# Dilated attention moved from behind its projection into the tasks of the next one

**Profiler page.** The page is one execution under the profiler, slowest core; times in us unless marked ns, Lnnn a source line. Parts: engine busy times, 40 slices in busy tenths (PEclk is TensorE's granted clock), DMA queues, the critical chain, the costliest instruction groups (busy, mean ns, idle before and its releaser), DMA issues.

```text
span 3560.2 us, 46061 instructions
## 1 busy us (share of the span) xinstructions
PE 3407.3 (96%) x18322; PEld 2906.5 (82%) x18322; DVE 2273.2 (64%) x2230; ACT 1390.6 (39%) x1088; POOL 277.1 (8%) x125
## 2 busy tenths in 40 slices
PE   8999899999999999899999999979999999999999
PEld 7888788888888888688888888868788788788887
DVE  5653667888874466557888874467666556545664
ACT  5542443333333345443333333335533333343433
POOL 0400100111110000000111110000000001000000
PEclk9998999999999999999999999999999999999999
DMA  5543255555555544155555555544445435435544
GB/s 211 189 173 141 85 185 184 179 187 178 187 183 218 190 159 169 55 191 184 181 188 178 187 182 213 196 154 154 165 176 178 152 130 177 166 108 187 198 170 176
DMA packets 86233, 610.80 MB, mean 172 GB/s; under 512 B 9569, under 2 KB 10721, under 8 KB 12898
## 3 DMA queue, kind: packets, MB, share of 16 engines
q1 hardware_dynamic: 81792, 589.34, 46.4%
q10 hardware_dynamic: 4322, 19.73, 1.4%
HBM read 606.93 MB, written 2.10 MB: 171 GB/s over the span
## 4 chain that ended last, share of the span: by engine, by line
PE 80%; DVE 9%; ACT 4%; issue 3%; DVEq 1%; DMA 1%; POOLq 1%; POOL 0%; ACTq 0%; SPq 0%
PE acc L303 35%; PE acc L302 18%; PE acc L329 6%; PE acc L331 6%; PE acc L330 6%; DVE w_lo L226 5%; PE acc L299 3%; ACT w_hi L222 3%; PE acc L300 1%; DMA w_raw<-weights_dram 1%; PE acc L1587 1%; PE acc L1325 0%; PE acc L1638 0%; ACT over L1237 0%; PE acc L512 0%
## 5 line engine op out<-in xcount | busy, mean ns | idle before, releaser
L303 PE MATMUL acc<-x_hi_lo,w_hi 128*128 128x512 f32 x6240 | 2197.5, 396 | 0.0
L226 DVE TENSOR_TENSOR w_lo<-w_raw,w_hi 128x2048 fp32r<-128x2048 f32 x560 | 1386.8, 2477 | 1101.1 <-ACT w_hi L222 1099.2
L222 ACT ACTIVATE w_hi<-w_raw 128x2048 fp32r<-128x2048 f32 x556 | 1065.3, 1916 | 1949.5 <-PE acc L303 1487.1
L302 PE MATMUL acc<-x_hi_lo,w_lo 128*128 128x256 f32 x6240 | 1761.2, 282 | 15.5 <-DVE w_lo L226 14.5
L303 PEld LDWEIGHTS acc<-x_hi_lo,w_hi 128*128 128x128 f32 x6240 | 1175.4, 188 | 274.9 <-issue 4.1
L302 PEld LDWEIGHTS acc<-x_hi_lo,w_lo 128*128 128x128 f32 x6240 | 1181.7, 189 | 32.5 <-DVE w_lo L226 13.5
L329 PE MATMUL acc<-w_hi,hidden_hi_lo 128*128 128x512 f32 x832 | 324.2, 390 | 6.4 <-DVE w_lo L226 6.4
L330 PE MATMUL acc<-w_lo,hidden_hi_lo 128*128 128x512 f32 x832 | 323.7, 389 | 0.0
L331 PE MATMUL acc<-w_hi,hidden_hi_lo 128*128 128x512 f32 x832 | 323.7, 389 | 0.0
L299 PE MATMUL acc<-x_hi_lo,w_hi 128*128 128x512 f32 x416 | 160.7, 417 | 49.0 <-DVE w_lo L226 38.1
L329 PEld LDWEIGHTS acc<-w_hi,hidden_hi_lo 128*128 128x128 f32 x832 | 156.2, 188 | 40.3 <-issue 5.5
(11 more groups left out here) (263 smaller groups left out, 1934.4 us busy)
## 6 DMA issues: line engine op xcount, KB each, us to landing
w_raw<-weights_dram SPq DMA_DIRECT2D x560, 1024.0 KB, 4.8
over<-rows_dram ACTq DMA_DIRECT2D x10, 1024.0 KB, 7.4
u_tiles<-x_dram ACTq DMA_DIRECT2D x4, 512.0 KB, 10.4
resid<-x_tok_dram ACTq DMA_DIRECT2D x1, 2048.0 KB, 9.7
over<-w_gates_dram ACTq DMA_DIRECT2D x1, 2048.0 KB, 10.9
out_dram<-resid SPq DMA_DIRECT2D x8, 256.0 KB, 2.1
over<-con_dram ACTq DMA_DIRECT2D x5, 128.0 KB, 2.9
over<-con_dram ACTq DMA_DIRECT2D x2, 256.0 KB, 7.3
```

Of the source, the lines that this page charges most:

```text
L222: nc.scalar.activation(whi[:, slot, :], raw[:, slot, :], ACT.Copy).then_inc(weights_hi, 1)
L226: nc.vector.tensor_tensor(wlo[:, slot, :], raw[:, slot, :], whi[:, slot, :].bitcast(F32), ALU.subtract).then_inc(weights_split, 1)
L302: nc.tensor.matmul(*rest, start=False, stop=False)
L303: last = nc.tensor.matmul(*both, start=False, stop=(k == CK * nch - 1))
```

**Starting point.**

| what | value |
|---|---|
| median of 3 runs | 3554.47 us (3553.03 to 3558.13) |
| profiled execution, span | 3561.96 us, 3560.2 us |
| TensorE matmul, weight load busy | 96%, 82% of the span |
| VectorE, ScalarE, GpSimd busy | 64%, 39%, 8% |
| mean granted TensorE clock | 0.983 |
| behind `half0`: last projection matmul to the next | 2819.97 to 2862.26 us |
| behind `half1`: last projection matmul to the next | 3095.71 to 3139.70 us (43.99 us) |
| `gates`, from there to 3317.00 us | 177.30 us, TensorE busy 177.02 us |
| cast of a chunk (ScalarE), late in `half0` | 1.92 us |
| split of a chunk (VectorE), late in `half0` | 2.29 us |
| four reads of a task's banks (VectorE), end of `half0` | 2.50 us |

**Computes.**

```python
h = rms_norm_2(x, ln_pre_g[layer])
proj = jnp.einsum('bsd,de->bse', h, w_in[layer])
rnn_x, rnn_gate, q, k, v, attn_gate, g_rnn, g_attn = split_columns(proj)
...
q = partial_rope(q.reshape(B, S, N_ATTN_HEADS, HEAD_DIM), pos)   # the first 32 of 128 features
k = partial_rope(k.reshape(B, S, N_ATTN_HEADS, HEAD_DIM), pos)
...
for g, (window, dilation) in enumerate(DILATED_GROUPS):          # ((128, 1), (512, 4), (2048, 16))
    o_g, d_g = dilated_group_attention(q[:, :, g], k[:, :, g], v[:, :, g], window, dilation)
    outs.append(o_g)
    dens.append(d_g)
alpha = jax.nn.softmax(jnp.stack(dens, axis=0), axis=0)
o = jnp.sum(alpha[..., None] * jnp.stack(outs, axis=0), axis=0)
y_attn = jnp.einsum('bsc,cd->bsd', o * jax.nn.silu(attn_gate), w_attn_out[layer])
merged = jax.nn.sigmoid(g_rnn) * y_rnn + jax.nn.sigmoid(g_attn) * y_attn
```

**Modification.** The attention of `half0` is done during the first five tasks of `half1`, and that of `half1` during the first five of `gates`: per task one head position's scores and softmax (from the second chunk on) and the transposes of its probabilities (fourth chunk), and in the task behind it its outputs (second chunk). It uses the four banks that the projection has just left. The value tasks are multiplied token by token (`V_BY_TOKEN`, 96 matmuls of 512 columns a task), so that values need no transposes; the host lays their weights out so. Feature tiles have a new map, since the features of both halves are live together. Both rotations fetch their swapped features by DMA from SBUF to SBUF, started by ScalarE, in place of the permutation matmul; the one of the dilated attention acts on its 32 features alone. The diff, cut; the lines that fall out are the functions of the same names above:

```diff
 
-        def multiply(pe, name, moving, ready=None, cuts=(), extra=None, banks_read=None, before_k=None):
...
+                        if isinstance(i, int) and (i, t) in by_token:
+                            token_chunk(c, s, 4 * t, nch).then_inc(chunk_used, 1)
+                            continue
                         if c < nch - 1:
                             places = [(f, kk) for kk in range(CK) for f in range(CF)]
...
+        def token_chunk(c, s, bank0, nch):
+
+            for kk in range(CK):
+                k = CK * c + kk
+                hi, lo = (w[:, s, kk * CF * P:(kk + 1) * CF * P] for w in (whi, wlo))
+                for b in range(2):
+                    dst = acc[:, bank0 + b, :]
+                    x_hi_b, x_lo_b = (xhl[:, k, at0 + b * P:at0 + (b + 1) * P] for at0 in (0, T))
+                    nc.tensor.matmul(dst, x_hi_b, hi, start=(k == 0), stop=False)
+                    nc.tensor.matmul(dst, x_hi_b, lo, start=False, stop=False)
+                    last = nc.tensor.matmul(dst, x_lo_b, hi, start=False, stop=(k == CK * nch - 1))
+            return last
 
         def multiply_by_token(pe, name, moving, ready=None, cuts=(), banks_read=None):
...
                                      ALU.mult, ALU.mult).then_inc(ln_shift, 1)
+
+        def dve_store_half(hf):
+            by_feature = dve_store(dil_tile(0, 0) if hf == 0 else None)
+
+            def after(i, t, task, n):
+                dve = nc.vector
+                if not isinstance(i, int):
+                    by_feature(i, t, task, n)
+                    return
+                dve.wait_ge(chunk_used, n + 1)
+                first = dil_tile(hf, 2 * i + t)
+                if (i, t) in V_BY_TOKEN:
+                    for b in range(2):
+                        o = dve.tensor_copy(flat(tiles(first + 2 * b, 2)), acc[:, 4 * t + b, :])
+                else:
+                    for f in range(CF):
+                        o = read_out(u[:, first + f, :], 4 * t + f)
...
                 act.wait_ge(acc_free, TASK0["attn_in"] + j + 3)
                 act.activation(r_sq[:], heads(0, j), ACT.Square).then_inc(at_["sq"], 1)
             elif c == 2:
+                act.wait_ge(at_["g"], j + 1)
+                if isinstance(j, int) and j == 0:
+                    pass
+                else:
+                    act.wait_ge(at_["rot"], j)
+                half, n2 = P // 2, P // 4
+                for p0 in range(0, P, half):
+                    for to, of in ((p0, p0 + n2), (p0 + n2, p0)):
+                        act.dma_start(r_rot[to:to + n2], r_g[of:of + n2]).then_inc(at_["swap"], 16)
                 act.wait_ge(at_["ms_ps"], j + 1)
-                act.wait_ge(at_["g"], j + 1)
                 act.activation(r_rn[:].rearrange("p (b a) n -> p b (a n)", b=2),
                                acc[:, 4 * (1 - t):4 * (1 - t) + 2, :], ACT.Ln, bias=eps[:, 1:2], scale=1.0 / P)
                 act.drain()
             if c == 1:
                 dve.drain()
                 dve.tensor_scalar(r_g[:], four, col("qk_norm_g", j * 2), None, ALU.mult).then_inc(at_["g"], 1)
-            elif c == 2:
-                dve.drain()
-                dve.wait_ge(at_["con"], 48)
-                dve.wait_ge(at_["rot_ps"], j + 1)
-                dve.tensor_tensor(four, acc[:, 4 * (1 - t) + 2:4 * (1 - t) + 4, :].rearrange("p b (a n) -> p (b a) n", a=2),
-                                  wide(sin1[:], 4), ALU.mult).then_inc(at_["rot"], 1)
             elif c == 3:
+                dve.drain()
+                dve.wait_ge(at_["con"], 32)
+                dve.wait_ge(at_["swap"], j * 64 + 64)
+                dve.tensor_tensor(four, r_rot[:], wide(sin1[:], 4), ALU.mult).then_inc(at_["rot"], 1)
                 dve.drain()
                 dve.wait_ge(at_["cos"], j + 1)
                 dve.tensor_tensor(four, four, r_cos[:], ALU.add)
...
             for h in range(2):
                 o = pe.matmul(acc[:, b0 + h, :], ones[:], flat(r_sq[:, 2 * h:2 * h + 2, :]), start=True, stop=True)
             o.then_inc(at_["ms_ps"], 1)
-            pe.wait_ge(at_["con"], 48)
-            pe.wait_ge(at_["g"], j + 1)
-            for h in range(2):
-                o = pe.matmul(acc[:, b0 + 2 + h, :], perm1[:], flat(r_g[:, 2 * h:2 * h + 2, :]), start=True, stop=True)
-            o.then_inc(at_["rot_ps"], 1)
 
         def norm_turn_read(i, t):
 
             j = since(i, t, 1, NTURN + 1)
             if j is not None:
                 nc.tensor.wait_ge(at_["rn"], j)
-                nc.tensor.wait_ge(at_["rot"], j)
 
         def attn_act(act):
             act.wait_ge(acc_free, TASK0["attn_out"] + 2)
...
+        OD, D0 = MT, 24
+        V_BY_TOKEN = ((3, 0), (3, 1), (4, 0))
+        (cos2, sin2, mask0, mask1, t_cos, t_rot, dt0), end = over(
+            W0, [[P, T], [P, T], [P, 3 * P], [P, 3 * T], [P, 4, T], [P, 4, T], [P, 3, P]])
         assert end <= W0 + WSIZE
...
+        dmx, drs = small[:, 68:70], small[:, 70:72]
+
+        def dil_tile(hf, j):
+
+            if hf == 0:
+                return D0 + 4 * j
+            return D0 + 40 + 4 * j if isinstance(j, int) and j < 4 else D0 + 4 * j - 16
+
+        def q_tile(hf, g, m):
+            return u[:, dil_tile(hf, g) + m, :]
+
+        def k_tile(hf, g, m):
+            return u[:, dil_tile(hf, 3 + g) + m, :]
+
+        def v_tokens(hf, g, b, m):
+            v0 = dil_tile(hf, 6 + g) + 2 * b
+            return flat(u[:, v0:v0 + 2, :])[:, m * P:(m + 1) * P]
+
+        def gate_tiles(hf):
+            return tiles(dil_tile(hf, 9))
+        dl = {n: sem("dl_" + n) for n in ("con", "swap", "cos", "turned", "score_ps", "max", "exp", "prob",
+                                          "ptok_ps", "ptok", "out_ps", "out", "silu", "gated")}
+
+        DIL_DURING = ("half1", "gates")
+
+        def dil_act(hf, i, t, c):
+            act, w = nc.scalar, 2 * i + t
+            n = 4 * hf + w
+            if c == 1 and w < 4:
+                act.wait_ge(dl["max"], n + 1)
+                act.activation(dp0[:], dp0[:], ACT.Exp, bias=dmx[:, 0:1], accum_out=drs[:, 0:1])
+                act.activation(dp1[:], dp1[:], ACT.Exp, bias=dmx[:, 1:2], accum_out=drs[:, 1:2]).then_inc(dl["exp"], 1)
+            if c == 3 and w < 4:
+                bank = 4 * (1 - t)
+                act.wait_ge(dl["ptok_ps"], n + 1)
+                if n:
+                    act.wait_ge(dl["out_ps"], n)
+                act.activation(flat(dt0[:]), acc[:, bank, 0:3 * P], ACT.Copy)
+                act.activation(flat(dt1[:])[:, 0:4 * P], acc[:, bank + 1, :], ACT.Copy)
+                act.activation(flat(dt1[:])[:, 4 * P:6 * P], acc[:, bank + 2, 0:2 * P], ACT.Copy)\
+                   .then_inc(dl["ptok"], 1)
+            if c == 1 and w == 4:
+                act.activation(gate_tiles(hf), gate_tiles(hf), ACT.Silu).then_inc(dl["silu"], 1)
+
+        def dil_dve(hf, i, t, c):
+            dve, w, bank = nc.vector, 2 * i + t, 4 * (1 - t)
+            n = 4 * hf + w
+            if c == 1 and 1 <= w <= 4:
+                dve.wait_ge(dl["out_ps"], n)
+                dve.tensor_copy(u[:, OD + n - 1, :], acc[:, bank + 3, 0:T]).then_inc(dl["out"], 1)
+            if c == 1 and w < 4:
+                dve.wait_ge(dl["score_ps"], n + 1)
+                if n:
+                    dve.wait_ge(dl["ptok_ps"], n)
+                dve.scalar_tensor_tensor(dp0[:], acc[:, bank, 0:3 * P], SCALE, mask0[:], ALU.mult, ALU.add)
+                dve.scalar_tensor_tensor(dp1[:, 0:2 * T], acc[:, bank + 1, :], SCALE, mask1[:, 0:2 * T],
+                                         ALU.mult, ALU.add)
+                dve.scalar_tensor_tensor(dp1[:, 2 * T:3 * T], acc[:, bank + 2, 0:T], SCALE, mask1[:, 2 * T:3 * T],
+                                         ALU.mult, ALU.add)
+                dve.drain()
+                dve.tensor_reduce(dmx[:, 0:1], dp0[:], AX, ALU.max)
+                dve.tensor_reduce(dmx[:, 1:2], dp1[:], AX, ALU.max)
+                dve.drain()
+                dve.tensor_scalar(dmx, dmx, -1.0, None, ALU.mult).then_inc(dl["max"], 1)
+                dve.wait_ge(dl["exp"], n + 1)
+                dve.reciprocal(drs, drs)
+                dve.drain()
+                dve.tensor_scalar(dp0[:], dp0[:], drs[:, 0:1], None, ALU.mult)
+                dve.tensor_scalar(dp1[:], dp1[:], drs[:, 1:2], None, ALU.mult).then_inc(dl["prob"], 1)
+            if c == 2 and w == 4:
                 dve.wait_ge(dl["silu"], hf + 1)
                 dve.drain()
...
+                o = tiles(OD + 4 * hf)
+                dve.tensor_tensor(o, o, gate_tiles(hf), ALU.mult).then_inc(dl["gated"], 1)
+
+        def dil_pe(hf):
+            def extra(i, t, c):
+                pe, w, bank = nc.tensor, 2 * i + t, 4 * (1 - t)
+                n = 4 * hf + w
+                if c == 1 and w <= 4:
+                    pe.wait_ge(acc_free, TASK0[DIL_DURING[hf]] + w + 2)
+                    if w:
+                        pe.wait_ge(dl["ptok"], n)
```

(187 more changed lines are left out.)

94 lines of the change are left out of this document (11 added, 83 removed).

**Predicted.** The prediction took TensorE to bound the kernel where the change acts. Removing 122 us and adding 55 us (40 heads, 10 bank waits, 5 split waits) gave 67 us less: 3487 us, range 3464 to 3508 us.

**After the run.** The kernel now needs 1.8% less time.

The change made the kernel faster: 3491.97 us median of four runs (3491.25 to 3496.20) against 3555.74 us of the kernel before beside it, a ratio of 0.9823 with a 95% interval of 0.9806 to 0.9840. The forecast was 3487 us.

A forecast was written before the change was run, and what follows sets the result against it.

The forecast's parts named there:

- 122 us removed and 55 us added: Whole kernel: standstills, rotation matmuls and value savings removed, the heads' work and waits added; 67 us less.
- The standstills: Attention behind each half, where the projection stands still for 42.29 and 43.99 us; the change removes both, 86.3 us.
- TensorE's part of a head: Scores with short waits 1.7 us, transposes 1.0 us, outputs 0.94 and 1.35 us: 5 us a head, 40 us for eight.
- the wait for banks: At a head's start, VectorE frees the previous task's banks after 6.9 us against a 5.6 us first chunk; 10 us in eight.
- The 5 us set aside for splits held up by the softmax: Waits on splits that softmax and table loads hold up in the ordered queues of VectorE and ScalarE; 5 us added.
- the opposite outcome: Softmax chain delays the fourth chunk's split in head tasks; ten lose some 7.5 us each, about 3562 us; chance of slower 0.03.
- The rotation: Rotation matmuls of 12 tasks go, 1.72 us each, 20.6 us; five tasks of the earlier attention projection, 8.6 us.
- The values by token: Six value tasks of 96 matmuls at 0.220 us take 21.1 us each, against 22.2 us by feature; 6.6 us less.

**Why the prediction was right, and where three of its terms were not.**

The forecast was 67 us less, by 122 us removed and 55 us added; the measured difference is 63.8 us (3491.97 against 3555.74 us). The main cause of the gain is the one it put first: the attention no longer stands alone behind each half. Before, projection matmuls stopped for 42.3 and 44.0 us there; after, the same heads run inside the tasks of the next stage and cost 48.0 us in all, so the placement is worth some 38 us net, and about 40 us with the slower first matmuls behind the second standstill. With the attention put back behind each half, head by head, and rotation, values and tile map as in the change, the kernel took 3589.26 us, more than before the change. That attention stood still for 70 us behind the first half, longer than the interleaved one of the kernel before, so the difference of 97 us is more than the placement's worth.

Lengths of stages and tasks below run from VectorE's split of the third weight chunk to the same split of the next stage or task; a task has four chunks, and TensorE can multiply a chunk only when VectorE has split it.

- **The standstills, 86.3 us, were right.** The tenth tasks of the two halves, with what stands behind them, were 42.2 and 46.1 us longer before (64.8 and 68.7 us against 22.6 and 22.6 us), 88.3 us; some 2 us of it is the projection's restart behind the second, at a granted clock of 0.50 for 2.3 us and 0.65 for 3 us more.
- **TensorE's part of a head, 5 us, and the wait for banks, 10 us in eight, were right.** With and without heads, `gates` took 204.9 and 180.5 us, and the first nine tasks of `half1` 226.6 and 203.0 us: 24.4 and 23.6 us, together 48.0 us. The profile has 9.7 us of it as eight waits for the banks that VectorE reads after a split. With those reads put before the split in `gates`, that stage lost 5.9 us and its four waits. The cast, the split and the reads that lead to a wait were put at 6.9 us in the forecast; its three figures add to 6.7 us, which is what the trace after has, and each wait is 1.2 us, not 1.3 us.
- **The 5 us set aside for splits held up by the softmax were not needed.** No split in a task with a head held up TensorE; the softmax lies beside projection matmuls and is not in the chain of waits. For the same reason the opposite outcome, every head task longer by the softmax chain and 3562 us, did not come. It counted ten tasks at 7.5 us each, but the fifth task of each five has outputs alone; with the eight that have a softmax its own price gives 60 us and about 3547 us, still faster than before.
- **The rotation was the step that failed in size.** The forecast counted the full length of the permutation matmuls that a DMA replaces, 1.72 us a task in 12 tasks, 20.6 us, and 8.6 us in the earlier projection. Twelve tasks without heads in the way lost 12.8 us (six in `half0` went from 143.7 to 137.6 us; six in `half1` from 143.7 us to 137.0 us with the attention put back behind it); the two of them that multiply values token by token owe some 0.9 us of it to that, so the rotation was worth about 11.9 us. The earlier projection lost 4.8 us (2.6 to 5.0 us in the six profiles of kernels with this rotation). The matmuls had been covering a wait. GpSimd's cosine product starts just ahead of VectorE's split of the third chunk, which then takes 3.9 us and not 2.3 us; the permutation stood first in that chunk, and TensorE had work until the weights came. Without it TensorE waits up to 0.6 us. With the product moved behind the split, `half0` went from 226.5 to 223.5 us, 0.5 us a task; with two unread matmuls of the same size put back, to 232.0 us, 0.9 us a task, and with both edits it was 232.0 us again: with the matmuls in front, the late split costs nothing. The remaining 0.3 us of 1.72 us is TensorE's pace in the rest of the task: pairs of matmuls start 0.347 us apart with the unread matmuls and 0.353 us apart with the moved product alone; what sets this pace stays open. In the earlier projection ScalarE spends 2.9 us on starting the four copies, ahead of two table loads and two functions, and its next cast comes late; TensorE waited twice for a split in 100 us there, 0.7 us, where it had not before. That is a small part of the 3.8 us missing, and it was read from the traces, not tried.
- **The values by token were oversized.** The forecast took 0.220 us a matmul from a stretch of 80 us whose first part holds 41 matmuls of the stage ahead, 20 of them of half the columns. In the value tasks they start 0.227 us apart, 21.76 us a task. The three value tasks of `half0` took 68.9 us before, and 67.3 us by token with the unread matmuls in the permutation's place: 0.55 us a task, 3.3 us in six if both halves are taken alike, not 6.6 us.

The forecast had no term for the last task of `gates`, 24.6 us before and 22.6 us after (the stage behind it took 0.9 us more); the cause stays open. The four stages thus gained about 88 + 12 + 5 + 3 + 2 = 110 us, where 122 us were forecast, and paid 48 us, where 55 us were forecast: 62 us. Terms oversized on both sides largely cancelled, so it is in part luck that the total came within 5 us of the forecast.

The slow split is what the Trainium skill, "SBUF — State Buffer", section "Who interferes with whom", leads one to look for: a VectorE instruction with two SBUF inputs contends with a GpSimd instruction that reads SBUF; the ports they share are an exclusive lock, and the order of issue decides who blocks. The trace agrees: GpSimd's product, begun at 2625.57 us, ends at 2627.96 us, and the split, which reads two tiles and began at 2626.18 us, ends at 2630.11 us, 2.15 us after it, nearly its usual 2.29 us.

**What to carry to other kernels.**

A stretch in which the engine that bounds the kernel waits through a softmax can be won back by running the softmax inside the next projection, one head per task (here 86 us became 48 us): what remains is that engine's own share and the wait at the place where the inserted work needs a buffer that the ordered queue of another engine frees late, so look at what stands ahead of that read. Before counting the full length of work taken off the bounding engine, look whether it stood in front of a wait: what it covered comes back (here 1.72 us of matmuls a task were worth 0.9 us). An error on each side of a sum can hide both, so check terms by stage, not the total alone.

**What the runs showed of the hardware that was not expected.**

- A GpSimd product on 32 partitions takes as long as on 128: 2.39 us after, 2.41 us before, each with 1024 elements a partition; so cutting the rotation to its 32 features shortened neither it (in GpSimd) nor VectorE's part (1.21 us against 1.22 us).
- The granted clock fell to 0.61 in a standstill of 70 us in which TensorE was busy for 52% of the time, to 0.88 in one of 42.3 us with 68%, and to 0.82 in one of 44.0 us with 70%. In the first, six transposes took 1.29 us at a granted clock of 0.50, against 0.66 us at 1.00.
